# Scale applied behind the transposes in column halves, shift carried as one activation column, in a fused decoder layer

## The diff under test

The scale weights are loaded in column halves (features 0 to 511, then 512 to 1023) with halves of a's weights behind each. The lower four of the eight column blocks of hT are scaled as they are copied out of the transposes in blocks 0 and 1 (stage E), the upper four are copied plain and scaled in place when the second half has come (stage H); blocks 2 and 3 are scaled in the copies. Stage wa and the scaled copy of a's weights are gone, and so is stage R. Shift isn't added to hT: it becomes one column of it (SHIFT), whose product in u, gb, ga, ma and mb is read as a bias of the activation (`bias_of`), whose product in v is added by a matmul of two rows of ones with the product's high and low part (stages vs, vbias), and which is left out of a but for the last 16 tokens. The request of v's weights moves ahead of those of shift, and x tile 8 and those behind it are requested when the second scale half has landed.

```diff
-WEIGHTS = ("scale0", "scale1", "a", "shift0", "shift1", "v", "u", "gb", "ga",
+WEIGHTS = ("scale0", "scale1", "a", "v", "shift0", "shift1", "u", "gb", "ga",
...
-    w_from = {"scale0": w_ada_v[:, 0:4, D:2 * D], "scale1": w_ada_v[:, 4:8, D:2 * D],
+    w_from = {"scale0": w_ada_v[:, :, D:D + 512], "scale1": w_ada_v[:, :, D + 512:2 * D],
...
-    order = [("const", "first"), ("c",), ("W", "scale0"), ("W", "scale1"), ("const", "negh")]
+    order = [("const", "first"), ("c",), ("W", "scale0"), ("W", "a", 0), ("W", "scale1"), ("W", "a", 1), ("const", "negh")]
+
+    def pair(t):
+        return [("root", t, t + 2), ("xn", t), ("xn", t + 1)]
+
     for t in (0, 1, 2, 3, SAMPLE):
         order += [("X", t), ("root", t, t + 1), ("xn", t)]
-    order += [("T", 0), ("T", "s"), ("warm", 10, 0), ("E", 0), ("E", "s"), ("mod", "scale", 0), ("mod", "scale", 1), ("wa", 0)]
-    order += [("a", g, 0, 0) for g in range(4)] + [("wa", 1)]
-
-    def pair(t):
-        return [("root", t, t + 2), ("xn", t), ("xn", t + 1)]
-
-    order += [("X", 4), ("X", 5)] + pair(4) + [("a", 0, 0, 1), ("a", 1, 0, 1), ("X", 6), ("a", 2, 0, 1), ("a", 3, 0, 1), ("X", 7)]
-    order += [("T", 1, 0), ("E", 1, 0)] + pair(6) + [("W", "shift0"), ("W", "shift1"), ("W", "v")]
-    order += [("a", g, 1, 0) for g in range(3)] + [("T", 1, 1), ("E", 1, 1), ("a", 3, 1, 0)]
-    order += [("X", 8), ("X", 9)] + pair(8) + [("X", 10), ("X", 11)] + pair(10) + [("a", 0, 1, 1), ("a", 1, 1, 1)]
-    order += [("X", 12), ("a", 2, 1, 1), ("T", 2), ("E", 2), ("X", 13)] + pair(12) + [("a", 3, 1, 1), ("X", 14), ("X", 15)]
-    order += pair(14) + [("wa", "s"), ("a", 0, 2), ("a", 1, 2), ("T", 3), ("E", 3), ("a", 2, 2), ("a", 3, 2), ("a", 0, 3), ("a", 1, 3)]
-    order += [("mod", "shift", 0), ("mod", "shift", 1), ("R", 0), ("a", 2, 3), ("a", 3, 3), ("R", "s"), ("R", 1), ("a", "s"), ("R", 2), ("R", 3)]
-    for b in range(4):
-        if b == 3:
+    order += [("T", 0), ("T", 1), ("T", 2), ("mod", "scale", 0), ("T", 3), ("T", "s"), ("warm", 10, 0)]
+    order += [("E", 0, k) for k in range(4)] + [("E", 0, "high"), ("E", "s")]
+    order += [("X", 4), ("X", 5)] + pair(4)
+    order += [("a", g, 0, 0) for g in range(4)]
+    order += [("T", 4), ("T", 5), ("X", 6), ("X", 7)] + pair(6) + [("T", 6), ("T", 7)]
+    order += [("E", 1, k) for k in range(4)] + [("E", 1, "high")]
+    order += [("a", g, 1, 0) for g in range(3)] + [("mod", "scale", 1)]
+    order += [("H", 0), ("H", 1)]
+    order += [("X", 8), ("X", 9)] + pair(8)
+    order += [("a", g, 0, 1) for g in range(4)] + [("a", g, 1, 1) for g in range(3)] + [("a", 3, 1)]
+    order += [("X", 10), ("X", 11)] + pair(10) + [("T", t) for t in (8, 9, 10, 11)] + [("E", 2, k) for k in range(8)]
+    order += [("X", 12), ("X", 13)] + pair(12) + [("a", g, 2) for g in range(4)] + [("W", "v")]
+    order += [("X", 14), ("X", 15)] + pair(14) + [("W", "shift0"), ("W", "shift1")]
+    order += [("T", t) for t in (12, 13, 14, 15)] + [("E", 3, k) for k in range(8)] + [("a", g, 3) for g in range(4)]
+    order += [("vt", t) for t in range(4)] + [("mod", "shift", 0), ("mod", "shift", 1), ("H", "s"), ("vt", 4)]
+    order += [("vs",), ("a", "s"), ("vt", 5), ("vbias", 0, 3), ("vbias", 3, 6)]
+    order += [("v", 0), ("v", SAMPLE), ("v", 1), ("v", 2), ("vn", 0), ("v", 3), ("vn", SAMPLE), ("vn", 1), ("v", 4), ("vn", 2)]
+    order += [("const", "load"), ("W", "u"), ("v", 5), ("vn", 3), ("W", "gb")]
+    for t in range(6, 16):
+        if t % 3 == 0:
+            order += [("vbias", t, min(t + 3, 16))]
+        if t == 12:
             order += [("const", "rest")]
-        order += [("v", 0, 3)] if b == 0 else []
-        for t in range(4 * b, 4 * b + 4):
-            order += [("v", t)] + ([("vn", t - 2)] if t > 1 else [])
-        if b == 0:
-            order += [("const", "load")]
-        order += [("W", ("u", "gb", "ga", "ma0")[b])]
+        order += [("vt", t), ("v", t), ("vn", t - 2)]
+        if t in (8, 12):
+            order += [("W", {8: "ga", 12: "ma0"}[t])]
     order += [("W", "mb0")]
-    order += [("v", SAMPLE), ("vn", 14), ("tail",), ("vn", 15), ("vn", SAMPLE)]
+    order += [("vn", 14), ("tail",), ("vn", 15), ("nv", 15), ("nv", SAMPLE)]
...
+                j = {("scale", 0): 6, ("scale", 1): 3, ("shift", 0): 0, ("shift", 1): 1}[which, half]
+                bk = bank(("mod", which, half), "s1" if which == "scale" else "shift", half, j)
                 pe.wait_ge(s("silu_c"), at("silu_c", 0))
-                wait_weights("scale0" if which == "scale" else f"shift{half}")
-                wait_weights("scale1" if which == "scale" else f"shift{half}")
+                wait_weights(f"{which}{half}")
...
-                ks = range(4 * part[0], 4 * part[0] + 4) if b == 0 else range(8)
-                r0, r1 = (256 * part[0], 256 * part[0] + 256) if b == 1 else (0, 512)
-                c0 = NS + b * 512
+                if part == [1]:
+                    bk = bank_of["a", g, b]
+                else:
+                    bk = bank(("a", g, b), "a", (g, b), g + 4 * (b == 0))
+                ks = range(4 * part[0], 4 * part[0] + 4) if part else range(8)
+                c0 = NP + b * 512
                 for k in ks:
-                    pe.wait_ge(s("xh"), at("xh", (1, part[0], k // 4) if b == 1 else (b, k // 2)))
-                    pe.wait_ge(s("waD" if k % 2 == 0 else "waA"), at("waD" if k % 2 == 0 else "waA", k))
-                    ins = e.matmul(bk[:, r0:r1], slot_of["a"][:, k, g * 128:(g + 1) * 128], hT[:, k, c0 + r0:c0 + r1],
+                    wait_h(b, k)
+                    pe.wait_ge(s(f"d_a{k // 4}"), 16)
+                    ins = e.matmul(bk[:, :], slot_of["a"][:, k, g * 128:(g + 1) * 128], hT[:, k, c0:c0 + 512],
                                    start=k == 0, stop=k == 7)
                 if part != [0]:
                     ins.then_inc(s("bank"), up("bank", ("a", g, b)))
-            elif stage == "v" and len(at_) == 2:
-
-                for t in range(at_[0], at_[1] + 1):
-                    bk = bank(("v", t), "vg", t)
-                    wait_h(0)
-                    pe.wait_ge(s("d_v_low"), 16)
-                    for k in range(4):
-                        e.matmul(bk[:, :], hT[:, k, columns(t)], slot_of["v"][:, k, :], start=k == 0, stop=False)
-            elif stage == "v":
-                t = at_[0]
-                P = rows[t]
-                if t < SAMPLE:
-                    wait_h(t // 4)
+            elif stage == "vs":
+
+                bk = bank(("v", SAMPLE), "vg", SAMPLE, 1)
+                pe.wait_ge(s("hv"), at("hv", 0))
+                for k in range(8):
+                    ins = e.matmul(bk[0:98, :], hv[:, k, 0:98], slot_of["v"][:, k, :], start=k == 0, stop=k == 7)
+                ins.then_inc(s("bank"), up("bank", ("v", SAMPLE)))
+            elif stage == "vbias":
+
+                pe.wait_ge(s("v_row"), at("v_row", 1))
+                for n, t in enumerate(range(*at_)):
+                    first = t >= 6
+                    bk = bank(("v", t), "vg", t, (t - 2) % 8) if first else bank_of["v", t]
+                    p0 = 32 * (n + 1)
+                    ins = e.matmul(bk[:, :], ones_b[p0:p0 + 2, :], v_row[p0:p0 + 2, :], start=first, stop=not first)
+                    if not first:
+                        ins.then_inc(s("bank"), up("bank", ("v", t)))
+            elif stage == "vt":
+                t = at_[0]
+                first = t < 6
+                if first:
+                    bk = bank(("v", t), "vg", t, 4 + t if t < 4 else t - 2)
                 else:
-                    pe.wait_ge(s("hS"), at("hS", 0))
+                    bk = bank_of["v", t]
+                wait_h(t // 4, 7)
                 wait_weights("v")
-                bk = bank_of["v", t] if t < 4 else bank(("v", t), "vg", t)
-                for k in range(4 if t < 4 else 0, 8):
-                    ins = e.matmul(bk[0:P, :], hT[:, k, columns(t)], slot_of["v"][:, k, :], start=k == 0, stop=k == 7)
-                ins.then_inc(s("bank"), up("bank", ("v", t)))
+                for k in range(8):
+                    ins = e.matmul(bk[:, :], hT[:, k, columns(t)], slot_of["v"][:, k, :], start=first and k == 0, stop=not first and k == 7)
+                if not first:
+                    ins.then_inc(s("bank"), up("bank", ("v", t)))
...
+        def bias_of(key, p, bk):
+
+            n = of_z[key]
+            if p == 0:
+                e.activation(bz[:, n:n + 1], bk[:, SHIFT:SHIFT + 1], AF.Copy).then_inc(s("bz"), up("bz", key))
+                act.wait_ge(s("bz"), at("bz", key))
+            return bz[:, n:n + 1]
...
-            elif stage == "wa" and at_[0] != "s":
-                half = at_[0]
-                act.wait_ge(s(f"d_wa{half}"), 16)
-                act.wait_ge(s("s1"), at("s1", half))
-                for k in (4 * half + 1, 4 * half + 3):
-                    e.activation(slot_of["a"][:, k, :], wa_f[:, k, :], AF.Copy, scale=s1[:, k, 16:17]).then_inc(s("waA"), up("waA", k))
```

(142 more changed lines are left out.)

140 lines of the change are left out of this document (52 added, 88 removed).

## The computation

```python
mod = jax.nn.silu(c) @ w_ada + b_ada
shift, scale, gate = jnp.split(mod, 3, axis=-1)
h = rmsnorm(x, norm_gain) * (1.0 + scale[:, None]) + shift[:, None]
z = h @ w_in
a, ga, u, v, gb, ma, mb = jnp.split(z, [int(i) for i in cuts], axis=-1)
ya, new_pool = pool_mixer(a, prefix, pos0, pool_w, pool_b, pool_scale)
yb, new_v = spatial_gate(u, v, sgu_ln_g, sgu_ln_b, sgu_w, sgu_b)
merged = jax.nn.sigmoid(ma) * ((ya * jax.nn.silu(ga)) @ w_branch_a) + jax.nn.sigmoid(mb) * ((yb * jax.nn.silu(gb)) @ w_branch_b)
x = x + gate[:, None] * (merged @ w_out)
```

## Baseline

| what | value |
|---|---|
| median of 3 runs | 431.19 us (431.13 to 431.31) |
| the profiled execution's own time | 429.63 us |
| its span, slowest core | 428.1 us (cores 426.6 to 428.1) |
| granted TensorE clock, mean of each core | 0.988 to 0.993 |
| busy TensorE / VectorE / ScalarE / GpSimd | 398.0 / 241.3 / 182.0 / 117.7 us |
| share of the last chain: TensorE, DMA, VectorE | 80%, 6%, 5% |

### Its profile

One profiled execution on the slowest core, in us unless ns is written; L12 is line 12 of the kernel. 1 busy time (PEld: TensorE's weight loads), 2 busy tenths in 40 slices (PEclk: granted clock), 3 DMA queues, 4 the chain that ended last, 5 costly groups with the idle time before them and its releaser, 6 DMA issues.

```text
span 428.1 us, 7386 instructions; the slowest of 8 cores (426.6 to 428.1 us)
## 1 busy us (share of the span) xinstructions
PE 398.0 (93%) x2424; PEld 215.4 (50%) x2424; DVE 241.3 (56%) x415; ACT 182.0 (43%) x323; POOL 117.7 (27%) x157
## 2 busy tenths in 40 slices
PE   0279999999999999999999999999999999999993
PEld 0243745444555665555555555555555555444441
DVE  0252665567889796943323232223367557788885
ACT  0616746887634323333222222221212221677775
POOL 1300640166810863020132221242113223200000
PEclk9997999999999999999999999999999999999999
DMA  7999997749995160085070000049750421497434
GB/s 164 225 289 344 238 161 133 190 56 162 172 158 81 17 85 2 0 113 84 2 96 10 0 2 0 2 47 158 141 198 2 113 83 57 96 309 292 162 160 168
DMA packets 28057, 51.07 MB, mean 119 GB/s; under 512 B 1522, under 2 KB 18290, under 8 KB 28004
## 3 DMA queue, kind: packets, MB, share of 16 engines
q0 software_dynamic: 17744, 18.88, 31.9%
q1 hardware_dynamic: 10132, 31.46, 22.7%
q10 hardware_dynamic: 144, 0.26, 0.2%
HBM read 60.65 MB, written 9.28 MB: 163 GB/s over the span
## 4 chain that ended last, share of the span: by engine, by line
PE 80%; DMA 6%; DVE 5%; POOL 3%; issue 3%; ACT 2%; DVEq 0%; ACTq 0%; POOLq 0%
PE pbk L366 39%; PE pbk L555 12%; PE pbk L517 7%; PE pbk L442 7%; PE pbk L522 7%; DMA w_scale<-w_ada 6%; PE pbk L464 5%; DVE psw L724 2%; DVE apool L733 1%; PE pbk L504 1%; PE pbk L453 1%; POOL psumT L1015 1%; PE pbk L400 1%; PE pbk L420 1%; POOL pfx L1009 1%
## 5 line engine op out<-in xcount | busy, mean ns | idle before, releaser
L1042 POOL TENSOR_TENSOR mergedT<-sma,smb 128x412 bf16<-128x412 bf16 (+1 forms) x40 | 41.9, 1047 | 136.7 <-DVE smb L894 136.7
L891 DVE TENSOR_TENSOR sma<-pbk,sma 128x412 bf16<-128x412 f32 (+1 forms) x40 | 23.5, 587 | 92.7 <-PE pbk L517 91.8
L366 PE MATMUL pbk<-hT,w_ma 128*128 128x412 bf16 (+1 forms) x320 | 62.4, 338 | 0.0
L366 PE MATMUL pbk<-hT,w_mb 128*128 128x412 bf16 (+1 forms) x320 | 62.4, 337 | 0.0
L656 ACT ACTIVATE sma<-pbk 128x412 bf16<-128x412 f32 (+1 forms) x40 | 20.6, 515 | 90.5 <-PE pbk L366 90.3
L555 PE MATMUL pbk<-w_out,mergedT 128*128 128x512 bf16 x256 | 55.4, 379 | 0.0
L366 PEld LDWEIGHTS pbk<-hT,w_ma 128*128 128x128 bf16 x320 | 31.0, 98 | 25.2 <-issue 0.9
L366 PEld LDWEIGHTS pbk<-hT,w_mb 128*128 128x128 bf16 x320 | 31.2, 98 | 24.7
L555 PEld LDWEIGHTS pbk<-w_out,mergedT 128*128 128x128 bf16 x256 | 25.0, 98 | 30.1
L442 PE MATMUL pbk<-hT,w_a 128*128 128x512 bf16 (+1 forms) x160 | 32.7, 357 | 2.3 <-DVE w_a L772 1.2
L517 PE MATMUL pbk<-sga,w_bab 128*128 128x412 bf16 (+1 forms) x160 | 34.4, 337 | 0.0
(11 more groups left out here) (158 smaller groups left out, 536.6 us busy)
## 6 DMA issues: line engine op xcount, KB each, us to landing
xin<-xp SPq DMA_DIRECT2D x8, 512.0 KB, 15.7
xhi<-xp SPq DMA_DIRECT2D x8, 512.0 KB, 17.8
w_f<-w_out SPq DMA_DIRECT2D x2, 2048.0 KB, 10.9
xlo<-xp SPq DMA_DIRECT2D x8, 512.0 KB, 11.4
yp<-xhi SPq DMA_DIRECT2D x8, 512.0 KB, 5.7
yp<-xlo SPq DMA_DIRECT2D x7, 512.0 KB, 2.6
w_scale<-w_ada POOLq DMA_DIRECT2D x2, 1024.0 KB, 21.5
wa_f<-w_in SPq DMA_DIRECT2D x2, 1024.0 KB, 23.9
```

What stands on the lines that cost most here:

```text
L366: ins = e.matmul(bk[:, 0:c1 - c0], w[:, k, j * 128:(j + 1) * 128], hT[:, k, c0:c1], start=k == 0, stop=k == 7)
L891: e.tensor_tensor(sma[n % 3][:, 0:w], bk[:, 0:w], sma[n % 3][:, 0:w], ALU.mult).then_inc(s("t1"), up("t1", (i, p)))
L1042: e.tensor_tensor(mergedT[:, i, c0:c1], sma[n][:, 0:c1 - c0], smb[n][:, 0:c1 - c0], ALU.add).then_inc(s("merged"), up("merged", (i, p)))
```

## A guess before measuring

The prediction took TensorE to bound the first stage and all that follows, up to u's first matmul. Its terms, -3.9 + 3.5 + 5 + 4 + 2, gave about 11 us more: 442 us, between 435 and 448.

## Measured

Run time went up by 4.4%.

The changed kernel took 450.33 and 450.62 us in its undisturbed runs, the kernel before 431.16 us (430.76 to 431.31, 4 runs) beside it: ratio 1.0444, 95% interval 1.0421 to 1.0468, slower by about 19 us.

What follows compares the result with a forecast made beforehand.

Steps and rivals of the forecast that it cites:

- The loss is seen in u's first matmul: TensorE up to u's first matmul (104.07 us before): it stays busy behind that, so the forecast is of that start.
- The first a matmul comes 3.9 us earlier, at 27.2: Start of a on TensorE: a matmuls follow the warm matmuls, ending at 27.2 us, instead of starting at 31.15; -3.9 us.
- Sixteen extra matmuls in v cost 3.5 us: v stage on TensorE: 16 more matmuls, one per tile for the bias, at 0.22 us each; +3.5 us.
- Two holes of about 4 us, against 3 us of holes before: TensorE ahead of transposes in a: squares of tiles 10, 11 and 14, 15 stand behind a's copies; +5 us.
- The scaled copies pace the first a groups, 4 us: First a group of blocks 1 to 3: copies scaled one column block at a time cost 1 to 2 us each; +4.
- The second halves of the weights come late, 2 us: Scale and a weights: their second halves land late, with an estimated 2 us of waiting.
- The way to a faster end that the forecast named: Squares ready in time, a's 3.9 us kept, part of v hidden in shift's wait: about 427 us; faster 0.09.

## Afterwards

### Why the prediction was wrong

The forecast was 442 us, 435 to 448; the kernel took 450.3 and 450.6 us. The direction and the main mechanism were right, but three terms of the sum were mis-sized, all to the same side: the v stage grew by 7.1 us where 3.5 stood, the two holes cost 7.9 us more than before where 5 stood, and the earlier start of the first a matmuls gave 1.2 us where 3.9 stood.

What the time is made of. The stretch ahead of TensorE's first matmul of u became 20.6 us longer (104.07 to 124.68 us), and the stretch behind it stayed as long as it was (324.0 and 324.1 us). The main cause is the order of ScalarE's work: the squares of x tiles 10 and 11, and of 14 and 15, stand behind the copies of a whole block of a, though their x tiles have arrived, and TensorE then waits 4.07 and 4.09 us for them. With the squares alone put ahead of the copies, the kernel took 439.2 us, 10.8 us less by its ratio: the 8.2 us of the holes, and transposes and a matmuls that ran slowly behind them. The second cause is the v stage, which takes 7.1 us longer; with shift's product left out of it, 5.2 of these are gone from u's start, but only 1.0 us from the time.

The steps, one by one:

- *The loss is seen in u's first matmul.* Right for the change itself: 324.0 us lie behind it before and 324.1 after. (With v freed from shift's product it no longer holds: 327.1 us lie behind it there.)
- *The first a matmul comes 3.9 us earlier, at 27.2.* It came at 29.99, 1.2 us earlier. The forecast took the end of the warm matmuls before the change, 27.2, as the start. In the changed list they stand behind the first scale product, and end at 29.4: the first scale half landed only at 23.9, TensorE had stood 3.68 us for it, and the first half of a's weights, behind it in the same queue, ended the last wait.
- *Sixteen extra matmuls in v cost 3.5 us.* This term failed most. The matmuls themselves were cheaper than forecast, 2.7 us in all: a group of three two-row matmuls holds TensorE up for 0.33 us (110.11 to 110.44), as long as a single one does (121.33 to 121.65). But the stage grew by 7.1 us. The tiles of v are held open in the banks until shift's product has come, ScalarE stands idle for 14.21 us and starts its GELUs with a table load of 1.28 us when the first tile closes at 99.4; TensorE, whose next matmuls need the banks of tiles 0 and 1, waits 1.95 and 0.57 us, and the next 24 matmuls take 7.04 us for about 5.3, at a granted clock of 0.50 from 104 to 106 us. With the product of shift left out of v, so that every tile closes by itself, u started 5.2 us earlier.
- *Two holes of about 4 us, against 3 us of holes before.* The holes were met to a tenth. What stood against them was not: in the kernel before, the only wait for a tile's xn between the first a matmul and u is 0.24 us (and one of 0.94 for a copy, counted below). No row showed 3 us of holes there. The term is 7.9, not 5.
- *The scaled copies pace the first a groups, 4 us.* About right: waits of 1.13, 0.74 and 0.74 us ahead of them and 1.49 us for the copies in place, 4.1 against 0.9 before, and then the pace of the copies (3.2 us for eight). The first group behind the first hole took 3.5 us, for 1.7 of the groups behind it; with idle matmuls in the hole and the granted clock at 1.00 it took 0.45 us less (its copy starts 3.22 us behind its first matmul, for 3.67), so most of its slowness is the pace and not the clock. In time, the idle matmuls gained 0.9 us by the ratio (448.88 us), not clear of the intervals, with the mean clock at 0.986 for 0.973. So the half clock behind the two holes is a small part of the loss. That behind the wait of 1.49 us (9.62 us for 36 matmuls, 7.95 on a core that stayed at 1.00) and that in the v stage were not taken away by this run; by the rows they are some 1.7 us each.
- *The second halves of the weights come late, 2 us.* Not seen: neither the second scale product at 39.25 nor the a matmuls behind it waited for DMA.

The way to a faster end that the forecast named, that the squares are ready in time and v's work hides in the wait for shift, failed on both counts: the squares weren't, and the wait for shift made v longer.

Why the loss was not simply gained back. Behind v two chains run side by side: TensorE's matmuls of u, and ScalarE's last v tiles, GpSimd's sums, VectorE's pooling and sample gate, for which TensorE waits again. In seven traces of eight the span ended 322.8 to 323.9 us behind the start of the last GELU of a prompt v tile, whether TensorE or ScalarE had been late. In the kernel before alone, with ScalarE made 5 us late at the head of v and TensorE's work left as it was, the time rose by 8.0 us; there the end lay 325.5 us behind, 1.6 to 2.7 us more, about what the matmuls at half clock behind the wait add. So the kernel before had no room on that chain. With TensorE's v matmuls freed from shift alone, u's start gained 5.2 us and the time 1.0 (ScalarE's first GELU still waited for shift there, and its last came 3.1 us earlier); with the squares moved as well the kernel stayed at 436.5 us, with waits of 2.15 and 2.0 us for VectorE. That these last 5.9 us over the kernel before (ratio 1.0138) are ScalarE's late start is argued from those waits and not shown: the run that was to start ScalarE earlier only moved the stop into its middle, behind VectorE's work on shift, and took 435.7 us.

### What to carry to other kernels

When all engines walk one list, a stage moved for one engine moves on all of them: for each move, ask what the other engines now do first, and whether the engine that must not wait has work for just that time. A product that comes late should not be what keeps tiles open in every bank: the matmuls that add it were cheap, the engines that could not start on the tiles were not. Where two chains behind a stage are nearly as long as each other, an experiment that frees one shows its gain at the stage and not at the end, so look at both places.

### What the runs showed of the hardware

Three matmuls of two rows each, on partitions 32, 64 and 96 and into three banks, take no longer than one: 0.33 us and 0.32 us from the first to the next full matmul. One behind the other, at the 0.22 us that a full matmul of 512 columns takes, three would be 0.66. The Trainium skill, TensorEngine Tiling (Array Packing), Key Properties, says that different tiles of the array can load weights and run matmuls in parallel; the trace agrees.

An activation whose bias is a column of SBUF takes longer than one without: the sigmoid of ma took 604 ns for 515. The Trainium skill, ScalarE: Activation LUTs, What ACT_TABLE_LOAD costs, gives about 93 ns for such an operand; the trace agrees with 89 ns. ScalarE had time to spare there, so it cost nothing: from u's first matmul to the end it is 324.1 us for 324.0.

The two waits of 4.07 and 4.09 us on TensorE were each followed by some microseconds at half clock. These are rows of 2 us around the first, with the busy time of TensorE behind the length and the granted clock behind GpSimd's busy time:

```profile
54.00:56.00 2.00, 0.00 (x0) 0.00 (x0) 0.63 (x1) 2.00 (x5) 0.88 (x2) 0.88 0.00 0
...
60.00:62.00 2.00, 2.00 (x6) 0.67 (x6) 2.00 (x5) 0.00 (x0) 0.00 (x0) 0.50 0.88 108
...
64.00:66.00 2.00, 2.00 (x11) 0.91 (x10) 0.00 (x0) 0.60 (x1) 0.00 (x0) 1.00 0.95 109
```

The clock fell towards the end of the hole, was at 1.2 GHz while TensorE worked again, and at 2.4 GHz from 64 to 66 us. The length of a wait alone does not decide it in these runs. The wait of 3.68 us ahead of the first scale product left the granted clock at 1.00, and so did those of 2.15 to 3.09 us ahead of u where VectorE was late. The wait of about 1.5 us for the copies in place, in one and the same execution of the changed kernel, was followed by 0.50 from 42 to 44 us on five cores (0.54 on one of them) and by 1.00 on three: about 9.6 us for the 36 matmuls behind it on the former, 7.9 on the latter.
